# Last attention of a four-layer model: reordering scores, query slots, scalings and output slots

### What is the reference?

```python
q = (x @ w_q).reshape(b_, nb, WINDOW, ATT_KV_HEADS, ATT_GROUP, ATT_HEAD_DIM)
scores = jnp.einsum('bnqkgd,bnskd->bnkgqs', q, kb) * ATT_HEAD_DIM ** -0.5
scores = jnp.where(valid, scores - slopes * dist, -jnp.inf)
m = jnp.maximum(jnp.max(scores, axis=-1, keepdims=True), sink)
e = jnp.exp(scores - m)
probs = e / (jnp.sum(e, axis=-1, keepdims=True) + jnp.exp(sink - m))
out = jnp.einsum('bnkgqs,bnskd->bnqkgd', probs, vb)
return out.reshape(b_, s_, ATT_Q_HEADS * ATT_HEAD_DIM) @ w_o
```

### What was edited?

Of query slot 2, four of eight pieces now run on TensorE before the first scores, the rest behind them. On VectorE the zeros of dk_lo come earlier and the weight split of a query slot goes to the end of a round; on ScalarE the weight split comes before the exponentials. The last two of the eight scalings of each window are done by ScalarE (window_last) and counted by a semaphore of their own. The output slots 0 and 1 begin one window earlier, slot 2 joins behind them, and the two first pieces of slot 3 come before the last pieces of the other three. Banks are dealt out anew for this: values of windows 4 to 6 go to bank 2, those of window 7 to bank 4.

```diff
@@
 AHEAD = 3
 HALF = FC // 2
 FQ_BANKS = (0, 1, 2, 3, 6, 7)
+OUT_NEXT = {"c": tuple(range(KC)), "d": (1, 2, None) + tuple(range(3, KC))}
+OUT_BANKS = {"c": (0, 1, 2, 3), "d": (0, 1, 3, 2)}
 HEAD_AT = (1, 3, 5, 6)
 PHASES = 4
@@
         d_kv_evac, d_vt_full, d_kv_ready, dk_low, d_q_evac, dq_high, dq_low = (sem(n) for n in (
             "d_kv_evac", "d_vt_full", "d_kv_ready", "dk_low", "d_q_evac", "dq_high", "dq_low"))
-        ds_full, ds_ready, ds_max, ds_m, ds_nm, ds_exp, ds_sink, ds_den, ds_p = (sem(n) for n in (
-            "ds_full", "ds_ready", "ds_max", "ds_m", "ds_nm", "ds_exp", "ds_sink", "ds_den", "ds_p"))
+        ds_full, ds_ready, ds_max, ds_m, ds_nm, ds_exp, ds_sink, ds_den, ds_p, last_p = (sem(n) for n in (
+            "ds_full", "ds_ready", "ds_max", "ds_m", "ds_nm", "ds_exp", "ds_sink", "ds_den", "ds_p", "last_p"))
         dpt_full, dpt_ready, do_ready, doh_ready, dol_ready = (sem(n) for n in (
             "dpt_full", "dpt_ready", "do_ready", "doh_ready", "dol_ready"))
@@
         def window_bank(n, e):
             return bank[4 + 2 * e + n // 2][:, 2 * WINDOW * (n % 2):2 * WINDOW * (n % 2 + 1)]
+
+        def value_bank(c):
+
+            return bank[2 + c % 2 if c < KC // 2 else 2 if c < KC - 1 else 4]
         def by_phase(x):
@@
             def window_transpose(c):
                 pe.wait_ge(ds_ready, 8 * min(c + 2, KC))
                 for n in range(TT):
-                    pe.wait_ge(ds_p, 8 * c + 2 * n + 2)
+                    if n < TT - 1:
+                        pe.wait_ge(ds_p, 6 * c + 2 * n + 2)
+                    else:
+                        pe.wait_ge(last_p, 2 * c + 2)
                     for kt in range(0 if n else 1, 2):
                         for e in range(2):
                             last = pe.transpose(bank[4 + n][:, (2 * kt + e) * P:(2 * kt + e + 1) * P],
@@
             def window_values(c):
                 kv = c // 4
                 if c >= 2:
-                    pe.wait_ge(dol_ready, c - 1)
-                o = bank[2 + c % 2]
+                    pe.wait_ge(dol_ready, c if c > KC // 2 else c - 1)
+                o = value_bank(c)
                 for n in range(TT):
                     pe.wait_ge(dpt_ready, 4 * c + n + 1)
                     first = 0 if n else 1
@@
                                              start=(kt == first), stop=(kt == 1))
                 last.then_inc(do_ready, 1)
+            def out_parts(ns, ks):
+
+                pe.wait_ge(d_q_evac, KC)
+                pe.wait_ge(w_ready, SLOT["d_out"] + ns[-1] + 1)
+                for k in ks:
+                    pe.wait_ge(dol_ready, max(k + 1, 4))
+                    for n in ns:
+                        j = (SLOT["d_out"] + n) % RING
+                        last = product(bank[OUT_BANKS["d"][n]][:, :], weight(w_hi, j, k), weight(w_lo, j, k),
+                                       dcat_hi[:, k, :], dcat_lo[:, k, :], k == 0, k == KC - 1)
+                        if k == KC - 1:
+                            last.then_inc(slot_done, 1)
+
             def query_slot(n, ks):
                 if n >= 4 and not ks[0]:
                     pe.wait_ge(d_q_evac, n - 1)
@@
             two_chunks(SLOT["d_q"], bank[2:4], u_hi, u_lo, normed_input("d_q"), high_input("d_q"))
             pe.wait_ge(d_kv_evac, 2)
             for t in range(TT):
-                last = pe.transpose(bank[0][:, t * P:(t + 1) * P], ut[:, 1, t * P:(t + 1) * P], ident)
+                last = pe.transpose(bank[1][:, t * P:(t + 1) * P], ut[:, 1, t * P:(t + 1) * P], ident)
             last.then_inc(d_vt_full, 1)
-            pe.wait_ge(d_kv_ready, 5)
+            query_slot(2, range(4))
             pe.wait_ge(dk_low, 6)
             window_scores(0)
-            query_slot(2, range(KC))
+            query_slot(2, range(4, KC))
+            pe.wait_ge(d_kv_ready, 5)
             for c in range(KC - 2):
                 window_scores(c + 1)
                 if c:
@@
                 if c + 3 < KC:
                     query_slot(c + 3, range(KC - 2))
+                else:
+                    out_parts(range(2), range(2))
                 window_transpose(c)
                 if c + 3 < KC:
                     query_slot(c + 3, range(KC - 2, KC))
             window_scores(KC - 1)
             window_values(KC - 3)
-
-            def window_ready(k):
-
-                if k in (2, 5):
-                    window_transpose(KC - 2 if k == 2 else KC - 1)
-                elif k in (3, 6):
-                    window_values(KC - 2 if k == 3 else KC - 1)
-                pe.wait_ge(dol_ready, k + 1)
-
-            out_chunks("d_out", dcat_hi, dcat_lo, added("d_mix"), window_ready)
+            out_parts(range(2), range(2, 4))
+            out_parts(range(2, 3), range(2))
+            window_transpose(KC - 2)
+            out_parts(range(2, 3), range(2, 4))
+            out_parts(range(3), range(4, 5))
+            window_values(KC - 2)
+            out_parts(range(3), range(5, 6))
+            window_transpose(KC - 1)
+            out_parts(range(3), range(6, 7))
+            window_values(KC - 1)
+            out_parts(range(3, 4), range(2))
+            out_parts(range(3), range(7, 8))
+            out_parts(range(3, 4), range(2, KC))
+            for n in range(4, KC):
+                added("d_mix")(n)
+                chunk(SLOT["d_out"] + n, 0, bank[OUT_BANKS["d"][n % 4]][:, :], dcat_hi, dcat_lo)
             feed_forward("d")
             final_sums(1)
@@
             def add_over(l):
                 for n in range(KC):
-                    slot_over(SLOT[f"{l}_out"] + n)
+                    if OUT_NEXT[l][n] is not None:
+                        slot_over(SLOT[f"{l}_out"] + OUT_NEXT[l][n])
                     scaled_input(f"{l}_fpre", f"{l}_mix", (n,))
                     square_h(f"{l}_fpre", f"{l}_mix", (n,))
@@
             act.dma_start(dist[:, :], squares[:, 2 * P:]).then_inc(dist_landed, 16)
             slot_over(SLOT["d_kv"])
             act.wait_ge(slot_done, SLOT["d_kv"] + 2)
-            scaled_input("d_q", "c_ffn")
-            slot_over(SLOT["d_kv"] + 1)
+            scaled_input("d_q", "c_ffn", range(2))
             root("d_pre")
+            scaled_input("d_q", "c_ffn", range(2, KC))
             act.wait_ge(d_kv_evac, 1)
             for kv in range(2):
                 for e in range(2):
@@
                 for e in range(2):
                     act.activation(dq[rows_of(e), n % 2, e, :], ut[rows_of(e), n % 2, :], ACT.Copy).then_inc(dq_high, 1)
+            slot_over(SLOT["d_kv"] + 1)
             act.wait_ge(d_vt_full, 1)
-            act.activation(dv[:, :, :], bank[0][:, :].rearrange("p (t n) -> p t n", t=TT), ACT.Copy).then_inc(d_kv_ready, 1)
+            act.activation(dv[:, :, :], bank[1][:, :].rearrange("p (t n) -> p t n", t=TT), ACT.Copy).then_inc(d_kv_ready, 1)
             def window_exp(c):
                 _, nm, den, es = window_small(c)
@@
             slot_over(SLOT["d_q"])
             slot_over(SLOT["d_q"] + 1)
             window_exp(0)
-            slot_over(SLOT["d_q"] + 2)
             query_high(2)
             def window_out(c):
                 act.wait_ge(do_ready, c + 1)
-                act.activation(dcat_hi[:, c, :], bank[2 + c % 2][:, :], ACT.Copy).then_inc(doh_ready, 1)
+                act.activation(dcat_hi[:, c, :], value_bank(c)[:, :], ACT.Copy).then_inc(doh_ready, 1)
+
+            def window_last(c):
+
+                den = window_small(c)[2]
+                act.wait_ge(ds_den, 2 * c + 2)
+                for e in range(2):
+                    p = ds_[:, c % 2, TT - 1, e, :]
+                    act.activation(p, p, ACT.Copy, scale=den[:, 2 * TT - 2 + e:2 * TT - 1 + e]).then_inc(last_p, 1)
             for c in range(KC):
+                window_last(c)
                 if c:
                     window_out(c - 1)
                 for n in range(TT):
@@
                     act.wait_ge(dpt_full, 4 * c + n + 1)
                     after(act, do_ready, c)
                     act.activation(dpt[:, n, lo:], bank[4 + n][:, lo:], ACT.Copy).then_inc(dpt_ready, 1)
+                if c + 2 < KC:
+                    slot_over(SLOT["d_q"] + c + 2)
                 if c + 1 < KC:
                     window_exp(c + 1)
+                if c == KC - 2:
+                    act.wait_ge(slot_done, SLOT["d_out"])
+                    high_part(SLOT["d_out"] + AHEAD)
                 if c + 3 < KC:
-                    slot_over(SLOT["d_q"] + c + 3)
                     query_high(c + 3)
             window_out(KC - 1)
             add_over("d")
@@
                 for n in range(KC + 1):
                     if n < KC:
                         dve.wait_ge(slot_done, SLOT[f"{l}_out"] + n + 1)
-                        dve.tensor_tensor(h[:, n, :], h[:, n, :], bank[n % 4][:, :], ALU.add).then_inc(h_ready, 1)
+                        dve.tensor_tensor(h[:, n, :], h[:, n, :], bank[OUT_BANKS[l][n % 4]][:, :], ALU.add).then_inc(h_ready, 1)
                     if n:
```

(30 more changed lines are left out.)

### Where does the old version spend its time?

How to read it: one execution, slowest core, us unless ns; L and a number is a source line. 1 busy time by engine, 2 the same in 40 slices (tenths; PEclk the granted TensorE clock), 3 DMA queues, 4 the chain that set the end, 5 groups by cost and what they waited for, 6 DMA issues and landing times.

```text
span 2358.2 us, 36384 instructions
## 1 busy us (share of the span) xinstructions
PE 2309.6 (98%) x14188; PEld 1953.0 (83%) x14188; DVE 1329.6 (56%) x1934; ACT 874.9 (37%) x1337; POOL 3.3 (0%) x5
## 2 busy tenths in 40 slices
PE   9999999999999999999999999999999989999998
PEld 7788888889887888888988877888888768888888
DVE  6564745532767655542567665666633885766532
ACT  6444422222525622222442454333322664333322
POOL 0000000000000000000000000000000000000000
PEclk9999999999999999999999999999999999999999
DMA  4122243332362233323242112333333103233332
GB/s 160 63 63 82 86 120 98 98 98 90 115 188 93 81 98 98 95 93 98 72 123 82 55 46 87 92 97 98 98 96 94 63 28 99 90 97 98 98 95 85
DMA packets 82604, 218.70 MB, mean 93 GB/s; under 512 B 10944, under 2 KB 31808, under 8 KB 82496
## 3 DMA queue, kind: packets, MB, share of 16 engines
q1 hardware_dynamic: 75600, 208.23, 28.3%
q10 hardware_dynamic: 6896, 8.92, 1.2%
HBM read 212.78 MB, written 4.34 MB: 92 GB/s over the span
## 4 chain that ended last, share of the span: by engine, by line
PE 83%; DVE 9%; ACT 5%; issue 2%; DMA 1%; SPq 1%; ACTq 0%; DVEq 0%
PE bank L459 23%; PE bank L461 23%; PE bank L460 23%; PE bank L677 2%; PE bank L676 2%; PE bank L678 2%; DVE w_lo L1648 2%; ACT w_hi L1112 1%; ACT ds L1585 1%; DVE m L1704 1%; DVE acc L1677 1%; DVE h L1709 1%; PE bank L835 1%; DVE small L2318 1%; DVE ds L2337 1%
## 5 line engine op out<-in xcount | busy, mean ns | idle before, releaser
L459 PE MATMUL bank<-u_hi,w_hi 128*128 128x512 f32 (+1 forms) x2090 | 797.4, 382 | 13.9 <-DVE w_lo L1648 7.0
L1112 ACT ACTIVATE w_hi<-raw 128x1024 fp32r<-128x1024 f32 x378 | 399.8, 1059 | 1075.4 <-PE bank L461 943.4
L460 PE MATMUL bank<-u_lo,w_hi 128*128 128x512 f32 (+1 forms) x2090 | 787.4, 377 | 0.0
L461 PE MATMUL bank<-u_hi,w_lo 128*128 128x512 f32 (+1 forms) x2090 | 787.2, 377 | 0.0
L1648 DVE TENSOR_TENSOR w_lo<-raw,w_hi 128x1024 fp32r<-128x1024 f32 x378 | 461.3, 1221 | 397.2 <-ACT w_hi L1112 396.7
L459 PEld LDWEIGHTS bank<-u_hi,w_hi 128*128 128x128 f32 x2090 | 393.8, 188 | 94.4 <-DVE w_lo L1648 7.8
L461 PEld LDWEIGHTS bank<-u_hi,w_lo 128*128 128x128 f32 x2090 | 393.9, 188 | 72.6
L460 PEld LDWEIGHTS bank<-u_lo,w_hi 128*128 128x128 f32 x2090 | 394.0, 189 | 71.2 <-issue 1.2
L459 PE MATMUL bank<-hid_hi,w_hi 128*128 (+1 forms) x440 | 173.4, 394 | 0.0
L461 PE MATMUL bank<-hid_hi,w_lo 128*128 (+1 forms) x440 | 172.5, 392 | 0.0
L460 PE MATMUL bank<-hid_lo,w_hi 128*128 (+1 forms) x440 | 170.8, 388 | 0.0
(11 more groups left out here) (303 smaller groups left out, 2477.2 us busy)
## 6 DMA issues: line engine op xcount, KB each, us to landing
raw<-weights_dram SPq DMA_DIRECT2D x365, 512.0 KB, 3.5
bz<-gated_dram SPq DMA_DIRECT2D x32, 268.0 KB, 4.1
raw<-weights_dram ACTq DMA_DIRECT2D x13, 512.0 KB, 4.4
gated_dram<-bz SPq DMA_DIRECT2D x8, 274.0 KB, 3.1
h<-x_t_dram SPq DMA_DIRECT2D x8, 256.0 KB, 6.0
out_dram<-m SPq DMA_DIRECT2D x4, 256.0 KB, 2.4
out_dram<-m ACTq DMA_DIRECT2D x4, 256.0 KB, 2.5
cmask<-masks_dram ACTq DMA_DIRECT2D x4, 224.0 KB, 4.0
```

Of the source, the lines that this page charges most:

```text
L459: pe.matmul(out, wh, xh, start=start, stop=False)
L460: pe.matmul(out, wh, xl, start=False, stop=False)
L461: return pe.matmul(out, wl, xh, start=False, stop=stop)
L1112: act.activation(w_hi[:, j, :], raw[:, j, :], ACT.Copy).then_inc(hi_ready, 1)
```

### What were the times without the change?

| | us |
|---|---|
| median of three runs | 2360.6 |
| the profiled execution | 2360.0 |
| its span in the profile | 2358.2 |
| TensorE (PE) busy | 2309.6 (98%) |
| VectorE (DVE) busy | 1329.6 (56%) |
| ScalarE (ACT) busy | 874.9 (37%) |
| load of one weight slot, 512 KB, issue to landing, median | 3.5 |
| last attention in the span, first query slot to last window's values | about 1833 to 1949 |

### What was expected?

TensorE was taken to set the end of the last attention, losing time by waiting: 17.1 us to be had, less 6 us for new waits and slack, gives 11 us, so 2349.6 us, range 2345 to 2355.

### What happened to the run time?

The kernel now needs 0.53% less time.

The median of five runs is 2347.97 us (2346.26 to 2349.52) against 2360.6 us for five of the kernel before (2358.33 to 2361.3); the ratio to the kernel before is 0.9947, with a 95% interval of 0.9935 to 0.996. The profiled execution has a span of 2345.8 us where it was 2358.2.

The account below looks back on a forecast made before the run.

Parts of the forecast that it names:

- 17.1 us of waits and slow clock: TensorE in the last attention: 6.8 us waiting for low parts, 6.0 us for scalings, plus 3.0 and 1.3 us of slower matmuls.
- slow clock: After TensorE's two long waits, granted clock 0.83 and 0.91 of a 20 us stretch, counted as 3.0 and 1.3 us.
- new waits and slack: TensorE waits of 1.6, 1.5, 1.2 and 0.7 us, together 5 us, plus 1 us of slack, taken off the gain.
- The steady part: Loop of 11.84 us: its chain shrinks by about 1.6 us to 10.2, under TensorE's own 10.9.
- four rounds give some 3.5 us: Steady loop of the last attention: the shorter chain, counted over four rounds, saves some 3.5 us.
- The start: Before the first scores: half a query slot (2.7 us) and low parts about 1 us sooner remove the 3.9 us wait.
- The end: Where query slots run out: output parts fill the 4.0 us wait, the third slot the two waits of 1.0 us.
- The other side: ScalarE falls behind, giving the loop a 12.5 us chain in eight rounds, 2366 us; any slower result got 0.04.

### Why was the prediction right, and where it was off?

The prediction was 2349.6 us, 11 us less than before, and the kernel took 2347.97 us, 12.6 us less. The main cause is the shorter round of VectorE and ScalarE: with the eight scalings back on VectorE and the weight split back in its old place, and all else left changed, the kernel took 2355.8 us, and its attention was 8.5 us longer than the changed kernel's, of 12.6 us in all. With the output slots alone back in their old order it was 3.0 us longer, with the half query slot alone back behind the first scores 0.7 us shorter. That leaves 1.8 us, which no run undid: the reordering at the start, and whatever the parts share.

The prediction added up what TensorE loses, 17.1 us of waits and slow clock, and took off 6 us for new waits and slack. Such a sum does not depend on which part of the change removes a loss. So the total came out near although the shares given to the parts did not.

**The steady part: right in mechanism, too small in price.** The prediction read from the chain of waits that a round of 11.84 us would lose the weight split (1.13 us) and a quarter of the scalings (0.5 us), shrink to 10.2 us and fall below TensorE's own work of 10.9. It did: scores begin every 10.77 us, TensorE does not pause there, and VectorE is busy 19.53 of 20 us. What sets a round is the largest of three lengths, and the experiments show each: TensorE's work, 10.77 us in the changed kernel; VectorE's work, 11.26 us with all scalings back on it, when it has no wait at all; and the chain through the exponentials, 11.3 us with the split back on it, when VectorE waits 2.6 us in four rounds for ScalarE. With both back it is 11.84 us. Hence either half alone gives back part (3.1 and 5.1 us of the attention), and their sum is nearly the whole.

One floor the prediction did not look at: VectorE's own work. The weight split moved within VectorE's round and did not leave it. That round is 10.74 us without a wait, so it could not come down to the chain's 10.2. It lies 0.03 us below TensorE's 10.77, so the omission cost nothing, which was luck. The 10.2 us themselves never show; 11.32 us with the split on the chain less the split's 1.13 gives an estimate of 10.2, as forecast.

The step that fell short is the count of rounds: "four rounds give some 3.5 us". The four, from the scores of window 2 to those of window 6, gave 4.0 us (47.1 us before, 43.1 after), but the chain sets the windows behind them too. From the scores of window 6 to the end of the attention the kernel with the old round needed 67.4 us, the changed one 63.8: 3.5 us that the prediction had put down to the output slots.

**The start: the right wait, the wrong remedy.** The prediction said that half a query slot ahead of the first scores would remove a wait of 3.9 us and the slow clock behind it. Both are gone after the change. But with the half slot alone undone, a wait of 2.7 us and a spell of half clock came back (0.91 granted from 1840 to 1860 us) and the kernel took 2348.53 us, as fast as the changed one. The lost time was made up where TensorE waits for VectorE and ScalarE anyway: two waits of 1.5 and 1.4 us disappeared, VectorE's first scalings began at the same place in the stage (27.74 us in, 27.76 in the changed kernel), TensorE stayed 0.54 us late through the steady part, and that went too ahead of the scores of window 7, which wait 0.8 us for ScalarE's copies in both kernels and begin at 84.4 us in both. Here an engine that waits for another one a little later anyway lost nothing by standing still earlier. The wait is 2.7 us and not 3.9 without the half slot because the low parts of the queries come 1.1 us sooner (first scores 14.42 us into the attention, 15.55 before); the reordering of VectorE's and ScalarE's work at the start does that. It was not undone by itself, so its share of the 12.6 us is argued from the traces alone: with the old round put back the kernel was still 1.9 us ahead of the kernel before at the scores of window 6, half slot and reordering together.

**The end: the third and fourth slots do most of it.** The prediction let the output parts fill a wait of 4.0 us and the third slot two waits of 1.0 us. With the whole output part undone the attention was 3.0 us longer (2351.64 us), with the early start kept and only the third slot and the early pieces of the fourth undone 2.4 us (2349.61 us). The early start of slots 0 and 1 fills the long wait, yet without more matmuls behind it the time comes up again as waits of 1.15 us ahead of the last transposes and 1.5 us ahead of the last piece of those slots: TensorE had done its work sooner and stood still later.

**The new waits: right.** Foreseen were 1.6, 1.5, 1.2 and 0.7 us and 1 us of slack. Measured were 1.5 us ahead of the second scores, 1.4 ahead of the first transposes, 0.7 ahead of the values of window 5, the sixth, 1.3 for the fifth output slot's weights, and 0.8 us ahead of the last scores, which wait for ScalarE's copies: 5.7 us where 6 were allowed.

**The missing term.** The sum of 17.1 us left out matmuls that wait inside a group: the transposes ran at the pace at which VectorE scaled their pieces, and counted as busy. They covered 16.8 us before and 14.2 after. About half of these 2.6 us had been counted as slow clock (the transposes of window 5 took 3.26 us, then 2.05). The other half, some 1.3 us, had not been counted, and is most of the 1.6 us by which the prediction was too cautious; the new waits, 5.7 us in place of 6, are the rest. That the slow clock counted, 4.3 us, was worth just that is an estimate.

**The other side.** The prediction's danger was ScalarE, with a longer list, becoming the chain at 12.5 us a round. It is busy 17.3 of 20 us in the steady part, and VectorE never waits for it there. Its two scalings cover 0.91 us and take only 0.53 off VectorE (2.06 - 1.53), but it does them while VectorE does the other six:

```profile
1893.20 0.91 ACT L1638 ACTIVATE ds<-ds,small 128x256 f32<-128x256 f32 x2
```

The Trainium skill, "ScalarE: Activation LUTs", section "What ACT_TABLE_LOAD costs", puts an ACTIVATE with immediate operands at 186 ns plus 0.833 ns for each element of a row, and about 93 ns more for each operand that is a column with one value per partition, as the scale is here. For 256 elements that is an estimate of some 492 ns by that page; the trace agrees, with a mean of 504 ns.

### What carries over to other kernels?

A round of this pipeline lasted as long as the largest of these: TensorE's work in it, VectorE's work in it, and the chain that goes through all engines. Read them all from the trace before pricing a move, since taking time from one pays only down to the next. Work that nobody needs yet (a weight split for a later slot) belongs into the time in which its engine waits for somebody else. A wait early in such a stage may cost nothing, so undo a filler by itself before counting its wait as won; and look at groups of small matmuls fed piece by piece, whose waiting counts as busy time.

### What did the runs show of the hardware?

TensorE's clock was at half (0.50, that is 1.2 of 2.4 GHz) in the matmuls behind single waits of 3.9 us (before) and 2.7 us (half slot undone; 2 us from each trace below), and 0.53 over 4 us behind one of 3.0 us (output part undone); behind waits of 1.5 us in the changed kernel it stayed at 1.00. The Trainium skill, "TensorE: Matmul & The Clock Gate", section "Part 1: The HAM clock gate", says that the clock is throttled by default and released by activity; these rows agree.

```profile
1849.00:1851.00 2.00, 1.96 (x9) 2.00 (x10) 1.77 (x3) 1.98 (x3) 0.00 (x0) 0.50 0.00 0
```

```profile
1848.00:1850.00 2.00, 1.83 (x8) 1.86 (x9) 1.74 (x4) 1.98 (x3) 0.00 (x0) 0.50 0.35 143
```

Not expected was that a spell of half clock can cost nothing: with the half slot undone the first 14 of the 16 matmuls of the scores stood some 0.21 us apart where it is 0.12 at full clock, and the time stayed within the intervals of the changed kernel's. In the kernel with the whole steady part undone the clock fell to 0.57 over 4 us without a wait longer than 1.9 us, behind a stretch of 4 us in which TensorE had been busy 2.1 us:

```profile
1920.00:1924.00 4.00, 2.09 (x18) 1.65 (x16) 3.91 (x8) 2.52 (x6) 0.00 (x0) 1.00 0.00 0
1924.00:1928.00 4.00, 3.48 (x26) 3.19 (x27) 3.93 (x13) 2.03 (x10) 0.00 (x0) 0.57 0.01 2
```
